# Opening of a two-block transformer kernel: tokens in four transfers, squares summed on TensorE, and a new order of the first weight blocks

**Profile.** One profiled execution on the slowest core, in us unless ns is written; L12 is line 12 of the kernel. 1 busy time (PEld: TensorE's weight loads), 2 busy tenths in 40 slices (PEclk: granted clock), 3 DMA queues, 4 the chain that ended last, 5 costly groups with the idle time before them and its releaser, 6 DMA issues.

```text
span 1242.0 us, 23613 instructions
## 1 busy us (share of the span) xinstructions
PE 1158.2 (93%) x10243; PEld 816.8 (66%) x10243; DVE 579.5 (47%) x1153; ACT 342.2 (28%) x792; POOL 132.3 (11%) x175
## 2 busy tenths in 40 slices
PE   5998788788799999999999999999999979999996
PEld 2434676678678888888888887667687643433333
DVE  4189834546656999992132712563262130111113
ACT  4334335455413221111102202444420132111102
POOL 0002734434101001220000000000000000000000
PEclk9999899999999999999999999999999979999998
DMA  9771200000337433343443333111345459999991
GB/s 393 317 276 68 102 20 13 21 12 13 147 145 293 173 136 136 143 154 147 150 166 138 120 136 136 68 68 69 143 196 201 160 209 408 422 421 421 421 421 65
DMA packets 28040, 225.05 MB, mean 181 GB/s; under 512 B 3425, under 2 KB 6625, under 8 KB 7329
## 3 DMA queue, kind: packets, MB, share of 16 engines
q1 hardware_dynamic: 27536, 222.17, 45.6%
q0 software_dynamic: 256, 1.06, 0.3%
q10 hardware_dynamic: 144, 0.31, 0.1%
HBM read 220.39 MB, written 1.05 MB: 178 GB/s over the span
## 4 chain that ended last, share of the span: by engine, by line
PE 83%; DVE 9%; DMA 3%; issue 3%; ACT 2%; SPq 0%; DVEq 0%; ACTq 0%
PE ps L783 33%; PE ps L1479 9%; PE ps L1246 6%; PE ps L1325 5%; PE ps L1530 5%; PE ps L915 4%; PE ps L1491 2%; DMA mem<-late_ada 2%; PE ps L1377 2%; PE ps L917 2%; DVE mem L2163 2%; PE ps L815 1%; PE ps L1456 1%; DVE mem L2064 1%; ACT mem L1595 1%
## 5 line engine op out<-in xcount | busy, mean ns | idle before, releaser
L783 PE MATMUL ps<-mem 128*128 128x256 f32 (+2 forms) x1952 | 475.7, 400 | 1.6 <-DVE mem L2484 1.0
L783 PEld LDWEIGHTS ps<-mem 128*128 128x128 f32 x1952 | 365.3, 189 | 103.3 <-issue 35.7
L2340 DVE SCALAR_TENSOR_TENSOR mem<-ps,mem 128x189 f32<-128x189 f32 (+2 forms) x352 | 148.2, 431 | 12.2 <-ACT mem L1813 1.4
L915 PE MATMUL ps<-mem 64*64 64x64 f32 (+1 forms) x2176 | 99.0, 233 | 19.8 <-DVE mem L2079 5.3
L1479 PE MATMUL ps<-mem 128*34 128x512 f32 x512 | 112.6, 593 | 0.0
L915 PEld LDWEIGHTS ps<-mem 64*64 64x64 f32 x2176 | 84.2, 134 | 33.8 <-issue 10.9
L917 PE MATMUL ps<-mem 64*64 64x64 f32 (+1 forms) x2176 | 98.4, 234 | 4.1 <-issue 4.1
L1595 ACT ACTIVATE mem<-ps 128x512 f32<-128x512 f32 (+4 forms) x110 | 68.0, 639 | 93.9 <-PE ps L917 69.8
L917 PEld LDWEIGHTS ps<-mem 64*64 64x64 f32 x2176 | 83.8, 134 | 5.1 <-issue 5.0
L2572 DVE TENSOR_TENSOR mem<-ps,mem 128x512 f32<-128x512 f32 x32 | 22.2, 693 | 133.0 <-PE ps L1491 133.0
L1479 PEld LDWEIGHTS ps<-mem 128*34 128x34 f32 x512 | 29.7, 112 | 77.0 <-issue 76.8
(11 more groups left out here) (310 smaller groups left out, 1267.7 us busy)
## 6 DMA issues: line engine op xcount, KB each, us to landing
mem<-experts SPq DMA_DIRECT2D x96, 1024.0 KB, 15.2
mem<-weights SPq DMA_DIRECT2D x44, 2048.0 KB, 8.3
mem<-late_ada SPq DMA_DIRECT2D x16, 1024.0 KB, 4.8
mem<-weights SPq DMA_DIRECT2D x3, 1536.0 KB, 6.7
mem<-tokens SPq DMA_DIRECT2D x1, 2048.0 KB, 7.9
mem<-mem SPq DMA_DIRECT2D x32, 64.0 KB, 2.1
mem<-consts SPq DMA_DIRECT2D x1, 1519.0 KB, 17.8
mem<-consts POOLq DMA_DIRECT2D x1, 777.0 KB, 4.7
```

The lines of the kernel that those rows point to most:

```text
L783: last = mm(bank(j % banks)[:, 0:nn], w[:, kc, c * P:(c + 1) * P], rr(kc), start=kc == 0, stop=kc == KD - 1)
L915: mm(out[hp, 0, j], lhs[hp, 0, j], rhs[hp, 0, j], start=True, stop=True)
L2340: n(stt(out=o, in0=src[:, r0 + dy:r1 + dy, c0 + dx:c1 + dx], scalar=prm("ffn_conv", tap * 2 * NG + j), in1=o, op0=ALU.mult, op1=ALU.add))
```

**Timings so far.**

- time, median of 3 runs: 1245.42 us (1244.83 to 1246.14)
- profiled execution: time, span: 1243.76 us, 1242.0 us
- TensorE busy in the span: 1158.2 us (93%)
- VectorE, ScalarE busy: 579.5 us (47%), 342.2 us (28%)
- tokens, 2048 KB in one transfer: 7.9 us from issue to landing
- granted TensorE clock, 10 to 17 us: 1.00
- granted TensorE clock, 17 to 20 us: 0.50 to 0.51
- granted TensorE clock, 21 to 23 us: 1.00

**Computes.**

```python
mod_x = jax.nn.silu(c) @ ada_w[l] + ada_b[l]
mod_c = jax.nn.silu(c_ctx) @ ada_w[l] + ada_b[l]
sh1, sc1, g1, sh2, sc2, g2 = [m[:, None, :] for m in jnp.split(mod_x, 6, axis=-1)]
sh1c, sc1c, g1c, sh2c, sc2c, g2c = jnp.split(mod_c, 6, axis=-1)

h = modulate(rms_norm(x, norm1_g[l]), sh1, sc1)        # h * (1 + scale) + shift
hc = modulate(rms_norm(ctx, norm1_g[l]), sh1c, sc1c)
y, yc = token_mixer(h, hc, w_in[l], ...)               # begins with h @ w_in
...
return second_block(x, ...)                            # attention, then 16 experts
```

**Change tried.** The tokens are loaded in four transfers with a semaphore each instead of one, and the small table (identity and ones) goes ahead of them. ScalarE squares two chunks as their transfer lands. The VectorE additions are gone; TensorE sums the squares in eight products that accumulate in one bank. The block of the first projection is loaded as second instead of third block, and TensorE runs `first_projection(0)` and `(1)` ahead of `early_mod(1)`. A few semaphores of other stages are merged to make room for the new ones; the waits on them stay the same in meaning.

```diff
+TOKEN_PIECES = 4
+OPENING_ORDER = (0, 2, 1, 3, 4)
...
-        PREPARED = {"squares_added": 0, "early_mod": KD - 1, "early_coefs": KD}
+        PREPARED = {"early_mod": 0, "early_coefs": 1}
...
             sp.dma_start(cond, dram["cond"]).then_inc(S("cond_in"), 16)
-            sp.dma_start(tokens, dram["tokens"]).then_inc(S("tokens_in"), 16)
             first = CONST["headones"][0]
-            sp.dma_start(consts[:, 0:first], dram["consts"][:, 0:first]).then_inc(S("consts_in"), 16)
-            for b in range(W_OUT):
+            sp.dma_start(consts[:, 0:first], dram["consts"][:, 0:first]).then_inc(S("tables_in"), 16)
+            for n in range(TOKEN_PIECES):
+                part = slice(n * KD // TOKEN_PIECES, (n + 1) * KD // TOKEN_PIECES)
+                sp.dma_start(tokens[:, part, :], dram["tokens"][:, part, :]).then_inc(S("tokens_in%d" % n), 16)
+            for b in OPENING_ORDER + tuple(range(W_IN, W_OUT)):
                 if b == W_IN:
-                    sp.dma_start(decay_w, dram["decay_w2"]).then_inc(S("decay_in"), 16)
+                    sp.dma_start(decay_w, dram["decay_w2"]).then_inc(S("tables_in"), 16)
...
-            pe.wait_ge(S("consts_in"), 16)
+            pe.wait_ge(S("tables_in"), 16)
             pe.wait_ge(S("cond_act"), 1)
...
-            pe.wait_ge(*prepared("squares_added", KD - 1))
-            mm(bank(7), cst("ones"), squares[:, 0, :], start=True, stop=True).then_inc(S("norm_sums"), 1)
+            norm_sums("norm1", squares, KD, TB, 7)
             pe.wait_ge(S("cond_act"), 1)
             early_mod(0)
             turn_mod(0)
-            early_mod(1)
             have_block(pe, FIRST_IN)
             first_projection(0)
+            first_projection(1)
+            early_mod(1)
             turn_mod(1)
-            first_projection(1)
             early_mod(2)
             first_projection(2)
...
-            act.wait_ge(S("tokens_in"), 16)
-            norm("norm1", tokens, squares, KD, TB, 7, root, EPS)
+            norm("norm1", tokens, squares, KD, TB, 7, root, EPS,
+                 wait=lambda c: act.wait_ge(S("tokens_in%d" % (c * TOKEN_PIECES // KD)), 16))
...
-            for c in range(1, KD):
-                dve.wait_ge(S("norm_squares"), c + 1)
-                if c >= 2:
-                    dve.wait_ge(*prepared("squares_added", c - 1))
-                tt(squares[:, 0, :], squares[:, 0, :], squares[:, c, :], ALU.add).then_inc(S("prepared"), 1)
             dve.wait_ge(*norm_root("norm1"))
```

More of the change, by code:

```diff
@@ L846, in lora_pair @@
             def lora_pair(n):
-                pe.wait_ge(S("decay_in"), 16)
+                pe.wait_ge(S("tables_in"), 32)
                 if n >= 4:
@@ L1169, in _ @@
             pe.wait_ge(*scalar_single("var_root"))
-            pe.wait_ge(S("y_sum"), 3)
+            pe.wait_ge(S("y_sum"), NJ + 3)
             for j in range(NJ):
@@ L1308, in _ @@
             dense_product("proj2", lambda kc: u[:, kc, :], L, end=W_IN2 + 9, done=RAW_IN, skip=RAW_IN,
-                          wait_rhs=lambda kc: pe.wait_ge(S("gmix_norm"), kc + 1),
+                          wait_rhs=lambda kc: pe.wait_ge(S("stream_normed"), kc + 1),
                           wait_bank=lambda e, j: first_taken(j), after=rotate_heads)
@@ L2255, in _ @@
             bonus_term(3)
-            apply_norm("four", four, four, TX, root_f, root_f, lambda c: prm("fourier_g", c), "four_norm", NJ)
+            apply_norm("four", four, four, TX, root_f, root_f, lambda c: prm("fourier_g", c), "y_sum", NJ)
             keep_spread(STEPS - 1, 0)
@@ L2280, in gated @@
                 tt(rw[:, j, :], four_chunks(4)[:, j, :], y[:, 0, j, :], ALU.mult).then_inc(S("rw_ready"), 1)
-            dve.wait_ge(S("y_sum"), 1)
+            dve.wait_ge(S("y_sum"), NJ + 1)
             scale_head(0)
@@ L2375, in _ @@
             for c in range(KD):
-                tt(u[:, c, :], u_raw[:, c, :], rs2, ALU.mult).then_inc(S("gmix_norm"), 1)
+                tt(u[:, c, :], u_raw[:, c, :], rs2, ALU.mult).then_inc(S("stream_normed"), 1)
             for j in range(RAW_IN):
@@ L2379, in _ @@
                 tt(qb[:, j, :], bank(j)[:, 0:L], rs2, ALU.mult).then_inc(S("raw_taken"), 1)
-            apply_norm("final1", xres, H[:, :, META:L], TX, root, rstd, lambda c: prm("final_g", c), "H_ready")
+            apply_norm("final1", xres, H[:, :, META:L], TX, root, rstd, lambda c: prm("final_g", c), "stream_normed")
             n = Tally(S("lam_sums"))
@@ L2487, in _ @@
                 ts(router_pad[:, c, 0:NE], router[:, c, :], prm("g_ffn", c), None, ALU.mult)
-            dve.wait_ge(S("H_ready"), KD)
+            dve.wait_ge(S("stream_normed"), 2 * KD)
             for j in range(KD):
```

**Outcome.** Run time stayed within half a per cent, up by 0.49%.

| | before | after | ratio, 95% interval |
|---|---|---|---|
| time, median (4 runs each) | 1245.26 us | 1250.88 us | 1.0049 [1.0032, 1.0066] |
| again on another chip (35 runs of before, 12 of after) | 1246.83 us | 1249.92 us | 1.0028 [1.0017, 1.0039] |
| span of the profiled execution | 1242.0 us | 1248.4 us | |
| end of the first projections in it | 48.46 us | 51.69 us | |

A forecast was written before the change was run, and what follows sets the result against it. TensorE's end of the eight first projections, 48.5 us, was taken to set everything later. 3.1 us won less 2.7 us given back moves it 0.4 us earlier: 1245.0 us forecast, range 1242.8 to 1247.2 us.

The forecast's parts named there:

- The path: Opening, up to 48.5 us: TensorE sets the start of everything later, so the change is worth what it moves the projections' end.
- The head start: Before the first projection: earlier table and sums on TensorE start it at 21.1 us instead of 24.24, 3.1 us won.
- What is given back: Between projections: `early_mod(1)` costs 1.85 us, its row copy about 0.7, scaling the next tokens about 0.2; 2.7 us.
- the two sides: Opening: 3.1 us won before the first projection against 2.7 us given back between projections; the end 0.4 us earlier.
- The rival: Opening: the empty wait brings half clock, doubling some 6 us of products, about 1249 us; slower by over 0.2% had 0.11.
- The merged semaphores: Semaphores of other stages, merged to make room for the new ones: claimed to cost nothing.

**Why the prediction was wrong.**

The prediction was 1245.0 us, no change, with a range up to 1247.2; measured were 1250.9 us (ratio 1.0049) on one chip and a ratio of 1.0028 on another. The main cause, present in both traces of the changed kernel, lies behind the opening and was no term of the sum: the sums as eight products instead of one put 14 more matmul records into TensorE's program, and that costs 2 to 3 us later in the kernel. Seven tiny products that did nothing, added to the kernel before, made it slower by the ratio 1.0019 [1.0003, 1.0035] with the opening as long as before. The second cause, in some executions, is the half clock on the first two projections.

- **The path.** It said that what is won or lost is how far the end of the first projections moves. This step failed. With the old order and the sums left on TensorE the projections end at 48.5 us as before, and the kernel took 1.0027 [1.0012, 1.0042] of before; with the sums on VectorE again as well, 1.0000 [0.9987, 1.0012], each against the kernel before on its own chip. That the instructions alone cost time is measured. How they do it is read from the traces. TensorE stops in the scan (150 to 345 us, small matmuls over 64-token chunks) at places that move with the number of records, yet these stops are no longer in sum with added products (7.1 to 13.5 us, 9.8 to 15.6 us without). What is longer are two waits for VectorE: near 132 us 12.9 us instead of 11.2 to 11.8, where a pass of VectorE in the late modulation now meets GpSimd's work, and near 273 us 0.86 us instead of none, where a moved stop delays the products that VectorE's next copy needs. Both stand in all five traces with 14 or 20 added records and in no other; together they are about 2.2 us. A change in TensorE's instruction count is not local to the place where it is made.
- **The head start.** It had the sums end at 15.3 us and the first projection begin at 21.1 us. Measured were 15.7 to 16.1 and 21.6 to 22.0 us: the right terms, a little short, since the first sums go at half pace (in the first trace their weight loads begin 0.85 us apart up to 9.6 us and 0.43 us apart from 10.3 us on, though the profile lists the granted clock as 1.00 throughout).
- **What is given back.** It had 1.85 us for `early_mod(1)`, 0.7 for the copy and 0.2 of waiting, 2.7 us. With the new order alone on the kernel before, the projections ended 2.9 us later and the time rose by the ratio 1.0041 [1.0028, 1.0055], somewhat more than this shift. The term was right. At full clock the two sides nearly cancel as was forecast: the changed kernel's second trace ends its projections at 48.7 us, for 48.5 before.
- **The rival.** It named the half clock on sums and projections as the way to a slower end, at 1249 us; 6 us of products that take twice as long would by its own words add 6 us and give about 1251 us. The half clock on the projections is what one of two traces shows: the two projections take 7.17 us instead of 4.54, and their end goes to 51.7 us. Three extra products in the idle wait removed it in the trace (4.54 us), but added instructions too, and that kernel still took 1.0036 [1.0022, 1.0049] of before. So the rival, inside the 0.11 for any slower end, was given too small a chance, and yet it is not needed for a slower kernel: the execution without it was also 3 us above before. A time near its 1249 us is in part luck, for without it the kernel came out there by another way.
- **The merged semaphores.** It said that they cost nothing; alone they measured 1.0006 [0.9996, 1.0016].

What stays open: whether the two waits are all of the 2 to 3 us. Stretches at half clock between 150 and 400 us (none to 13.7 us in sum without added products, 10.2 to 17.1 us with them) come and go from run to run, in the kernel before too (1242.9 to 1250.4 us in 35 runs), and one trace of most kernels is too little to tell whether added records bring more of them. A delay of 2.9 us made of four extra products (8 records) cost 6 us without either of the two waits; the new order alone, the same 2.9 us with no product added, cost 4.0 us, and the intervals overlap. Why the clock fell in one execution of the changed kernel and not in the other, after nearly the same idle wait, no run shows.

**What to carry to other kernels.**

Work moved into an engine's idle wait is free only as long as it stays there; `early_mod(1)` was free in the wait for the scaled tokens and cost its full length as soon as it stood between projections. Before a faster step is built, look at what would release the next one: with the old order the block's transfer holds the projection until 24.2 us, whatever the sums do. And where one engine runs thousands of short instructions later on, instructions added to its program early can cost more there than where they stand. A stop that grew at one place is no proof, since others may have shrunk: add up the stops and the waits. And a difference of some tenths of a per cent needs a control that has the instructions without the work.

**What the runs showed of the hardware.**

In the scan TensorE stops without any releaser at fixed places of its program, about 126 matmul records (each with a weight load) or a multiple of that apart (from 8890 to 8764, 8636 and 8385 in the kernel before, counted from the end). Most of these stops leave it idle for 0.3 to 1.7 us; one near 340 us takes 2.7 to 4.0 us in ten of eleven traces. The instruction queue moves 1.33 MB in 81 transfers, so about 16.4 KB each; that these loads are what TensorE waits for is inferred from the spacing, not shown.

The Trainium skill, "Runtime: NRT & Kernel Launch", section "Instruction fetch mechanics", says that an engine's instructions are refilled in blocks of 16 KiB or 256 instructions. The trace agrees with the size (16.4 KB a transfer) and the spacing (126 records with their weight loads are 252 instructions). It also says that crossing a block is mostly hidden; if these stops are such crossings, it is not in the scan, with idle times of 1.16 to 1.71 us at one such place in the six traces of kernels with added products.

A pass of VectorE over 128x1024 elements took 1.28 us while GpSimd was idle. In the five traces where GpSimd had begun an elementwise product 0.04 to 0.71 us earlier, the pass took 1.64 to 2.32 us and ended 2.35 us behind GpSimd's start each time, as if it waited for its turn. What the two engines share there no run shows.

The granted clock was 1.00 or 0.50 over any longer stretch. After an idle wait of some 2 us ahead of the first projections it was 0.50 for some 7 us (20.4 to 27.3 us) in one execution of the changed kernel and stayed at 1.00 in another.
